# Constant matmuls in TensorE's waits of a two-block transformer kernel

## The diff under test

A helper issues n matmuls of the constant matrix of ones with another constant matrix, 128x128 by 128x128, into a bank that is free at that place; nobody reads the sum. It is called behind the sums of each norm but the first and the last (13 matmuls), ahead of the first projection (10), ahead of the delta-net heads (9), at the end of each feed-forward (12), ahead of attention's first turn (15) and behind the routing's counts (16).

```diff
+    def keep_busy(self, n, bank=4):
+        for _ in range(n):
+            self.nc.tensor.matmul(self.ps[:, bank, 0:P], self.const("ones"), self.const("incl0"), start=True, stop=True)
...
     def sums_on_tensor(self, pe):
...
         mm.then_inc(self.sums_ready.up(1), 1)
+        core.keep_busy(self.pause)
...
 def gdn_project: tensor
             mm = nc.tensor.matmul
+            core.keep_busy(10, 7)
             for c in range(CHUNKS):
...
 def gdn_heads: tensor
+            core.keep_busy(9, 0)
             decays(0)
             condition()
             products(0)
...
 def ffn: tensor
             pe.wait_ge(*S["act_used"].at(tiles))
             w.tell(pe.nop())
+            core.keep_busy(12, 0)
...
 def attention: tensor
             scores(0)
             scores(1)
+            core.keep_busy(15, 6)
             for h in range(Q_HEADS):
                 turn(h)
...
 class Route: on_tensor
         mm.then_inc(self.counted.up(1), 1)
         pe.wait_ge(*self.copied.at(4))
+        core.keep_busy(16, 2)
```

More of the change, by code:

```diff
@@ L368, with __init__ @@
 class Norm:
-    def __init__(self, core, src, y, stat, eps, centred, out, affine, prepare=None, x=None, x_affine=None, after=None):
-        self.after = after
+    def __init__(self, core, src, y, stat, eps, centred, out, affine, prepare=None, x=None, x_affine=None, pause=13, after=None):
+        self.after, self.pause = after, pause
         self.core, self.src, self.y, self.stat, self.eps, self.centred = core, src, y, stat, eps, centred
@@ L1357, in first_block @@
     norm1 = Norm(core, hall, sq, stat, EPS, False, h, lambda k: [
-        (slice(0, TC), g1[:, k, 1:2], mod1[:, k, 1:2]), (slice(TC, TALL), g1[:, k, 0:1], mod1[:, k, 0:1])], prepare1)
+        (slice(0, TC), g1[:, k, 1:2], mod1[:, k, 1:2]), (slice(TC, TALL), g1[:, k, 0:1], mod1[:, k, 0:1])], prepare1, pause=0)
     late_landed = core.sem("late_landed")
@@ L2303, in second_block @@
     g, b = core.col("ln_g", 4, KT), core.col("ln_b", 4, KT)
-    store(core, x, Norm(core, x, sq, stat, LN_EPS, True, x, lambda k: [(slice(0, T), g[:, 3, k:k + 1], b[:, 3, k:k + 1])]), out)
+    store(core, x, Norm(core, x, sq, stat, LN_EPS, True, x, lambda k: [(slice(0, T), g[:, 3, k:k + 1], b[:, 3, k:k + 1])], pause=0), out)
     core.at = base
```

## What the kernel has to compute

```python
def first_block(x, ctx):                       # one layer
    h = modulate(rms_norm(x), ...)             # 256 context and 256 latent tokens
    x = x + gate * gdn_mixer(h)                # projection, 8 heads of chunked delta rule, w_out
    return x + gate * conv_glu(modulate(rms_norm(x), ...))   # width 2816

def second_block(x):
    h = modulate(rms_norm(x), ...)
    x = layer_norm(ALPHA * x + g * even_mixer(h))            # pooling and windowed attention, 8 heads
    x = layer_norm(ALPHA * x + g * swiglu(h))                # width 2816
    x = layer_norm(ALPHA * x + g * spatial_gating_mixer(h))
    return layer_norm(ALPHA * x + g * moe_swiglu(h))         # 8 experts, top 2, width 3584
```

## Baseline

| what | value |
|---|---|
| median of three runs | 2298.44 us (2298.42 to 2298.65) |
| profiled execution, its time | 2298.17 us |
| its span | 2296.4 us |
| mean granted TensorE clock | 0.947 |
| TensorE matmul busy | 2095.5 us (91%), 12466 instructions |
| VectorE / ScalarE / GpSimd busy | 487.0 / 337.8 / 217.2 us |
| DMA | 550.85 MB, mean 240 GB/s |

### Its profile

One profiled execution on the slowest core, in us unless ns is written; L12 is line 12 of the kernel. 1 busy time (PEld: TensorE's weight loads), 2 busy tenths in 40 slices (PEclk: granted clock), 3 DMA queues, 4 the chain that ended last, 5 costly groups with the idle time before them and its releaser, 6 DMA issues. The chain is left out here.

```text
span 2296.4 us, 28746 instructions
## 1 busy us (share of the span) xinstructions
PE 2095.5 (91%) x12466; PEld 1301.6 (57%) x12466; DVE 487.0 (21%) x1066; ACT 337.8 (15%) x741; POOL 217.2 (9%) x228
## 2 busy tenths in 40 slices
PE   5999799998999987899999879998999899989896
PEld 3755576666888855788887663333333333333433
DVE  1554255552211113200011230010100000000102
ACT  3312233321100023200002220000000000000001
POOL 0110666730000000000000000000000000000000
PEclk8999999999999996999999979999999999999998
DMA  9222555567333341223441029999899989998893
GB/s 402 76 73 82 198 198 185 203 231 292 140 143 141 135 173 37 74 110 119 175 183 56 0 99 386 402 420 428 347 402 423 428 351 401 424 428 368 330 382 148
DMA packets 40908, 550.85 MB, mean 240 GB/s; under 512 B 4560, under 2 KB 6736, under 8 KB 6992
## 3 DMA queue, kind: packets, MB, share of 16 engines
q1 hardware_dynamic: 40784, 549.02, 58.9%
HBM read 547.96 MB, written 1.05 MB: 239 GB/s over the span
## 5 line engine op out<-in xcount | busy, mean ns | idle before, releaser
L1244 PE MATMUL ps<-arena,ring 128*128 128x256 f32 x1408 | 317.7, 383 | 8.1 <-ACT arena L435 8.1
L1244 PEld LDWEIGHTS ps<-arena,ring 128*128 128x128 f32 x1408 | 270.2, 192 | 49.1 <-issue 8.8
L2019 PE MATMUL ps<-ring,arena 128*64 128x512 f32 (+1 forms) x608 | 248.8, 566 | 0.0
L2018 PE MATMUL ps<-ring,arena 128*64 128x512 f32 (+1 forms) x544 | 218.8, 560 | 20.4 <-DMA ring<-weights 19.7
L2018 PE MATMUL ps<-arena 128*64 128x512 f32 (+1 forms) x480 | 190.2, 552 | 10.6 <-DMA arena<-weights 7.4
L591 PE MATMUL ps<-arena,ring 128*128 128x256 f32 (+1 forms) x512 | 170.9, 491 | 0.0
L2019 PE MATMUL ps<-arena 128*64 128x512 f32 (+1 forms) x416 | 161.0, 542 | 0.0
L1257 PE MATMUL ps<-arena,ring 128*128 128x256 f32 x704 | 158.7, 378 | 0.0
L2018 PEld LDWEIGHTS ps<-ring,arena 128*64 128x64 f32 x544 | 75.1, 142 | 145.3 <-issue 135.1
L496 PE MATMUL ps<-arena,ring 128*128 128x256 f32 x640 | 144.9, 389 | 9.2 <-ACT arena L435 4.1
L2052 PE MATMUL ps<-arena 128*64 128x512 f32 (+1 forms) x656 | 134.0, 610 | 13.8 <-issue 8.2
(11 more groups left out here) (311 smaller groups left out, 2283.9 us busy)
## 6 DMA issues: line engine op xcount, KB each, us to landing
ring<-weights SPq DMA_DIRECT2D x178, 2048.0 KB, 12.3
arena<-weights SPq DMA_DIRECT2D x76, 2048.0 KB, 19.8
ring<-weights SPq DMA_DIRECT2D x6, 1024.0 KB, 5.1
arena<-tokens SPq DMA_DIRECT2D x1, 2048.0 KB, 19.4
arena<-consts SPq DMA_DIRECT2D x1, 1572.0 KB, 14.3
ring<-weights SPq DMA_DIRECT2D x1, 1536.0 KB, 6.5
arena<-params SPq DMA_DIRECT2D x1, 1410.0 KB, 10.9
arena<-tokens SPq DMA_DIRECT2D x1, 1024.0 KB, 31.9
```

What stands on the lines that cost most here:

```text
L1244: mm = nc.tensor.matmul(core.ps[:, f % banks, half * T:(half + 1) * T], tile[:, k, j * P:(j + 1) * P], rhs[:, k], start=(k == 0), stop=(k ...
L2018: first = mm(bank[0:64, 0:t.cols], tokens[:, k], wa[:, k], start=(k == 0), stop=(k == KT - 1))
L2019: last = mm(bank[64:128, 0:t.cols], tokens[:, k], wb[:, k], start=(k == 0), stop=(k == KT - 1))
```

## On the chip

The edit saved 0.71% of the run time.

The changed kernel takes 2281.21 us, the median of five runs (2278.85 to 2286.57), against 2298.44 us (2297.16 to 2300.51) for the kernel before: 17.2 us less, ratio 0.9929 with a 95% interval of 0.9915 to 0.9942.

A forecast was written before the change was run, and what follows sets the result against it. It took TensorE, its granted clock halved after known waits, to bound the kernel up to the experts. Norms and feed-forward ends 12, projection 2, attention 9 and routing 1 made 24 us less: 2274 us, range 2257 to 2291.

The forecast's parts named there:

- Norms and feed-forward ends, 18 us lost of which 12 come back: Seven norms and feed-forward ends lose some 18 us together to the halved clock; 12 of it counted as gained.
- a burst covers about half of a wait: All priced waits: bursts cover about half of each, so only part of the 41 us at most was counted, 24 us.
- The burst delays nothing where the wait is long enough: Inside the 4 us waits: 13 matmuls of 128 columns take under 3.0 us at full clock and delay nothing.
- slow bursts that overrun short waits: Short waits: if the clock still falls and slow bursts overrun them, the kernel ends slower, 2301 us; chance of slower 0.02.
- Attention, 14 us to be had and 9 counted: Attention's loop at half clock: full clock would give 14 us over seven heads; 9 counted.
- The price per head: Attention, each head of 6.62 us: its two TensorE parts, about 4.1 us, would be 2.05 at full clock.
- the clock would hold on TensorE's own work: Attention after its single burst: gain if the clock holds with TensorE busy about two thirds, as one norm suggested.
- First projection, 2 us: 50 narrow matmuls behind a 5.36 us wait: up to 5 us there and 2 behind; 2 of 7 counted.
- Delta-net heads, not in the sum: Ahead of the delta-net heads: the prediction gives no gain for this place.
- Routing, 1 us: Routing: about 2 us to be had at most, 1 us counted.
- What is gained ahead of the experts reaches the end: From ahead of the experts to the kernel's end: time gained starts their weight loads earlier and so reaches the end.

## Looking back

### Why the prediction was right and where it missed

It said 2274 us, 24 us less, as a sum of 12 at norms and feed-forward ends, 2 in the first projection, 9 in attention and 1 in the routing; 2281.2 was measured, 17.2 less, inside its range of 2257 to 2291. The one large term that came true did so by two errors that cancel.

**The main cause of the 17.2 us is the clock that stays up behind the norms and feed-forward ends.** With only those bursts left the kernel took 2284.1 us, 14.3 less than before; with only the other four kinds (ahead of the projection, the delta-net heads and attention, and in the routing) it took 2295.1, 3.3 less. That the clock does it, and not the mere filling of the wait, was shown by the same bursts with 8 columns instead of 128: behind one norm they lasted as long (2.96 us against 3.06), left as little idle (1.28 us against 1.18), the granted clock in the next window was 0.65 instead of 1.00, and the kernel took 2297.3 us, no different from before within the noise.

**Norms and feed-forward ends, 18 us lost of which 12 come back: the 12 is right, and partly by luck.** The traces give 12.0 us. Behind one norm 64 matmuls went from 16.92 to 14.45 us; at one feed-forward's end sixteen went from 6.71 to 3.69. The 18 was too much. The first of these places was priced at 2.9 us and gave 2.5, the others gave 3.0 and less, and all seven outside the routing come to about 13.5 us of half clock (an estimate: the 12.0 gained, and 1.5 more at the one place where sixteen matmuls still took 5.23 us and not 3.73). The reason given for taking two thirds, that a burst covers about half of a wait, was off too: a burst of 13 took 3.06 us and left 1.1 of 4. Most places were saved whole and two hardly at all. Behind the first block's feed-forward the sums took 5.23 us, before 5.83; there 2.40 us of the wait stayed empty. In the routing's norm the clock was still 1.00 after the wait and fell under the 32 matmuls of 8 columns that come next, which took 7.45 us in both kernels.

**The burst delays nothing where the wait is long enough: right** for the norms. The danger named, slow bursts that overrun short waits (2301 us), did not show in the time. In the routing the burst of 16 ran at half clock, took 6.72 us, and the gather of tokens behind it began 8.7 us after the counts, before 8.2. It cost nothing, as TensorE then waited 5.38 us for the experts' first weights anyway.

**Attention, 14 us to be had and 9 counted: this is the step that failed.** The price per head was near: 2.05 us expected, 1.86 measured (at full clock a head takes 4.76 us, before 6.62). TensorE's own work in a head fell by more, from 6.0 to 3.2 us, and its wait in a head grew from 0.65 to 1.6. What was wrong is that the clock would hold on TensorE's own work once the burst had carried it to the first head, an inference from one norm window with TensorE busy 2.53 of 4 us at clock 1.00. The first head's turn took 1.16 us, then came a wait of 2.55 us without a burst, the clock fell to 0.50 and stayed there until the last heads, though TensorE was busy for about 6 of each 6.6 us. One head was gained, 1.9 us, and 2.1 over the whole stage. With a burst in each head's wait as well the clock stayed at 1.00, the stage from first turn to output projection went from 45.5 to 35.7 us, and the kernel took 2273.2 us, 8.0 less than the changed one. Even then attention gave 11.8 us and not 14 (47.6 us in the kernel before), since a head gave less than priced and the last two of the eight are shorter than the rest.

**First projection, 2 us: measured 0.0.** From the small matmuls ahead of it to its wide ones it took 24.88 us in both kernels. The burst of 10 started only at half clock behind 3.73 us of idle time, the granted clock was 0.93 in the window from 46 to 50 us, and in the next windows, under 50 matmuls of 32 columns, it was 0.50 again: 10.88 us for them, exactly as before. Two other kernels with this burst took 24.5 and 24.6 us for the same stretch. The changed kernel reaches the wide matmuls 0.9 us earlier, but that was there before the first burst.

**Delta-net heads, not in the sum: nothing.** The first group behind the burst of 9 took 1.13 us in both kernels; in the kernel before the granted clock had not fallen there (1.00 from 240 to 248 us, through a wait of 3.17 us).

**Routing, 1 us: none that can be told from variation.** Its counts stand 14.7 us earlier, as does all before them. The gather's two groups took 1.92 and 2.03 us in place of 3.70 and 3.73, and most of that went into the wait for the weights. From the counts to the experts' first matmul it is 18.6 us, before 19.7, but 18.6 also with the bursts of 8 columns and 17.7 with no burst in the routing.

**What is gained ahead of the experts reaches the end: right.** The experts load weights with the DMA engines busy nearly all the time, but the first load hangs on the routing and moves with it: 14.7 us there, 17.2 by the medians, with an interval of about 13 to 20 us. The rest between the two is within what the stretch behind the routing varies by, 936.1 to 939.5 us in six traces.

In the kernel before, a norm's wait of 4.08 us was followed by a window at a granted clock of 0.57, and the burst ahead of the projection began at 0.50 and was followed by a window at 0.93. The Trainium skill, in "TensorE: Matmul & The Clock Gate", section "Part 1: The HAM clock gate", says that the slow clock is the default and that activity releases it; the traces agree. The same page of the Trainium skill, in the section "HAM oscillation — how this bites in real kernels", gives long idle gaps as what brings the clock down. The traces agree for the empty waits of 4 us; but with matmuls of 8 columns in the wait and only 1.28 us of it idle the clock fell as well (0.65), and there the measurement decides.

### What to carry to other kernels

A wait of about 4 us of TensorE ahead of wide 32-bit matmuls cost 1.3 to 3 us of half clock here beyond the wait itself, and a burst of matmuls of 128 columns on constants into a free bank gave it back; the same number with 8 columns in the same time gave nothing. Look for the place where the clock falls next: here one burst ahead of attention's loop saved one turn of it, as each turn had a wait of its own. Size the burst at full clock to end before the wait does (13 took 3.06 us), and remember that at half clock it lasts nearly twice as long (15 took 3.62 us at full clock, 16 took 6.72 at half). Before a gain is put down to a change, compare a stretch that starts just ahead of it: 0.9 us of this trace's gain lay ahead of the first burst.

### What the runs showed of the hardware

- A TensorE that the profile shows as fully busy may be at half clock and stay there: 50 matmuls of 32 columns, back to back with their weight loads, ran 10.88 us with the granted clock at 0.50 to the end of them, and attention in the kernel before stayed at 0.50 from 880 to 920 us with TensorE busy 34.2 of these 40 us.
- The busy time hides it. Attention's heads show 6 us busy of 6.6 at half clock; at full clock the same matmuls of a head took 3.2 us of 4.8. The share by itself tells nothing of the clock; the granted clock of a window does.
- The times of one kernel spread by more than the first few runs show: 2278.9 to 2286.6 us over five runs of the changed kernel. The first three runs of the kernel before lay within 0.3 us of each other, but its 19 later ones went from 2293.4 to 2300.6, so the bursts are not what spreads them. What that depends on was not tested.
